# The place of the out-projection quarter in TensorE's attention step

### Which function is being tuned?

```python
for qs, qe in bounds:                      # blocks of 128 queries
    s = jnp.einsum('bqhcd,bkhcd->bhcqk', q[:, qs:qe], k[:, :qe]).astype(f32) * scale
    causal = jnp.arange(qe)[None, :] <= jnp.arange(qs, qe)[:, None]
    p = jax.nn.softmax(jnp.where(causal, s, MASK_VALUE), axis=-1)
    a = p[:, :, 0] - lam * p[:, :, 1]
    outs.append(jnp.einsum('bhqk,bkhv->bqhv', a.astype(v.dtype), v[:, :qe]))
o = rms_norm(jnp.concatenate(outs, axis=1), subln_g) * (1.0 - lam_init)
mixed = jnp.concatenate([y_ssm, y_rec, o], axis=-1)
h = h + mixed @ w_out[layer]
h = h + hier_moe(rms_norm(h, norm_ffn_g[layer]), ...)
```

### Which lines change?

The out-projection quarter of a step is issued directly after the logits of the step and ahead of its ring jobs. Nothing else is changed; the order on the other engines and all waits are as they were.

```diff
             for n in range(NSTEP):
                 if n < NJOB:
                     pe_logits(pe, n)
+                if n >= 6 and (n - 6) // 4 < NT:
+                    pe_out_quarter(pe, (n - 6) // 4, (n - 6) % 4)
                 while r < len(ring) and step_of(*ring[r][:2]) <= n:
                     pe_ring(pe, r)
                     r += 1
-                if n >= 6 and (n - 6) // 4 < NT:
-                    pe_out_quarter(pe, (n - 6) // 4, (n - 6) % 4)
```

### What did one profiled run look like?

How to read it: one execution, slowest core, us unless ns; L and a number is a source line. 1 busy time by engine, 2 the same in 40 slices (tenths; PEclk the granted TensorE clock), 3 DMA queues, 4 the chain that set the end, 5 groups by cost and what they waited for, 6 DMA issues and landing times.

```text
span 1482.3 us, 18076 instructions
## 1 busy us (share of the span) xinstructions
PE 1231.4 (83%) x5706; PEld 823.8 (56%) x5706; DVE 833.2 (56%) x1205; ACT 586.9 (40%) x906; POOL 317.7 (21%) x228
## 2 busy tenths in 40 slices
PE   4999999999752857799999994599987999999940
PEld 3545434445442846355555553487766777777730
DVE  4910004145556967564444324578865887888838
ACT  4101143000002222454433320477765776777723
POOL 0300000000002311001111120244434444444432
PEclk7899999999875555899999995699999999999975
DMA  7612020100202001400111136558798696766137
GB/s 257 227 57 86 0 73 0 57 0 0 29 2 61 2 1 44 157 2 15 43 43 71 44 136 247 214 201 315 249 341 316 221 329 253 265 224 227 45 102 280
DMA packets 77463, 194.13 MB, mean 131 GB/s; under 512 B 6592, under 2 KB 12224, under 8 KB 77264
## 3 DMA queue, kind: packets, MB, share of 16 engines
q1 hardware_dynamic: 63808, 148.32, 28.7%
q0 software_dynamic: 8064, 29.36, 5.8%
q10 hardware_dynamic: 5536, 15.73, 2.7%
HBM read 213.76 MB, written 35.67 MB: 168 GB/s over the span
## 4 chain that ended last, share of the span: by engine, by line
PE 59%; DVE 16%; ACT 7%; DMA 7%; issue 5%; POOL 3%; SPq 1%; ACTq 1%; DVEq 0%; POOLq 0%
PE ps L361 14%; PE ps L1780 12%; PE ps L357 8%; PE ps L1454 8%; DMA weights<-in_w_up 5%; ACT split L1823 4%; POOL split L1742 3%; PE ps L1404 2%; PE ps L1427 2%; DVE split L1877 2%; PE ps L1109 1%; DVE mem L1961 1%; PE ps L1421 1%; DVE mem L996 1%; PE ps L1089 1%
## 5 line engine op out<-in xcount | busy, mean ns | idle before, releaser
L1780 PE MATMUL ps<-split 128*128 128x512 f32 x1728 | 431.7, 405 | 37.5 <-DVE split L1877 30.8
L1780 PEld LDWEIGHTS ps<-split 128*128 128x128 f32 x1728 | 325.7, 193 | 126.3 <-DVE split L1877 30.1
L1823 ACT CAST split<-weights 128x1024 fp32r x288 | 294.5, 1051 | 138.9 <-PE ps L1780 75.7
L1877 DVE TENSOR_TENSOR split<-weights,split 128x1024 fp32r<-128x1024 f32 x216 | 281.2, 1353 | 107.5 <-ACT split L1823 107.5
L1742 POOL TENSOR_TENSOR split<-weights,split 128x1024 fp32r<-128x1024 f32 x72 | 187.0, 2597 | 255.0 <-ACT split L1823 255.0
L361 PE MATMUL ps<-mem 128*128 128x512 f32 (+1 forms) x576 | 213.9, 526 | 0.8 <-DVE mem L292 0.8
L361 PEld LDWEIGHTS ps<-mem 128*128 128x128 f32 x576 | 102.0, 196 | 108.2 <-issue 106.3
L357 PE MATMUL ps<-mem 128*128 128x512 f32 (+2 forms) x288 | 122.4, 582 | 0.0
L1454 PE MATMUL ps<-mem 128*128 128x512 f32 x256 | 118.2, 606 | 0.8 <-DVE mem L1299 0.8
L806 POOL TENSOR_TENSOR mem<-mem 128x512 f32<-128x512 f32 x24 | 31.5, 1316 | 374.9 <-ACT mem L882 342.6
L1271 DVE TENSOR_REDUCE sml<-ps 128x1 f32<-128x1040 f32 (+7 forms) x64 | 46.6, 770 | 85.1 <-PE ps L1404 85.1
(11 more groups left out here) (372 smaller groups left out, 1410.8 us busy)
## 6 DMA issues: line engine op xcount, KB each, us to landing
weights<-in_w_gate SPq DMA_DIRECT2D x25, 2048.0 KB, 9.3
weights<-in_w_up SPq DMA_DIRECT2D x25, 2048.0 KB, 14.2
weights<-in_w_down SPq DMA_DIRECT2D x25, 2048.0 KB, 8.0
ye_d<-par ACTq DMA_DIRECT2D x24, 512.0 KB, 7.4
mem<-in_x SPq DMA_DIRECT2D x16, 512.0 KB, 4.1
ye_d<-mem POOLq DMA_DIRECT2D x16, 512.0 KB, 10.8
mem<-in_w_in SPq DMA_DIRECT2D x4, 2048.0 KB, 8.2
mem<-in_w_out SPq DMA_DIRECT2D x1, 4096.0 KB, 14.1
```

Of the source, the lines that this page charges most:

```text
L1780: mm = nc.tensor.matmul(ps[:, bank + h, :], x, w[place % RING][:, 512 * h:512 * h + 512], start=(k == 0 and p_ == 0), stop=(k == n - 1 and ...
L1823: nc.scalar.copy(WH[place % RING], raw(kind, k, q)).then_inc(wh_ready, 1)
L1877: nc.vector.tensor_tensor(WL[place % RING], raw(kind, k, q), WH[place % RING].bitcast(F32), ALU.subtract).then_inc(wl_dve, 1)
```

### What were the times without the change?

| | before |
|---|---|
| time, median of three runs | 1480.84 us |
| profiled execution, its time and its span | 1484.15 us, 1482.3 us |
| busy over the span: TensorE, VectorE, ScalarE, GpSimd | 83%, 56%, 40%, 21% |
| out-projection quarters, L1454 | 118.2 us in 256 passes (two a product), from 662.8 to 890.9 us |
| TensorE busy in the windows from 640 to 880 us | 17.7 to 20.0 of every 20 us |
| granted clock in the same windows | 1.00, but 0.91 from 720 to 740 us |

### Faster or slower?

Run time went up by 2.4%.

The changed kernel takes 1517.62 us (median of four runs, 1516.08 to 1518.95) against 1481.45 us before: ratio 1.0242, 95% interval 1.0224 to 1.0260, 36.2 us slower. The span of the profiled execution is 1514.9 us. The difference arises in attention: from the first logits to the start of the last residual addition the trace has 277.6 us before (614.5 to 892.1) and 313.8 us after (613.3 to 927.1), 36.2 us more. That this equals the difference of the medians is chance. The spans of the two profiled executions differ by 32.6 us, because outside the stage the profiled execution of the kernel before took 3.6 us longer; at 1484.15 us it was slower than its median.

A forecast was written before the change was run, and what follows sets the result against it. The prediction took TensorE to bound the attention stage from step 6 on. Its terms, 21 + 1.5 + 3 - 2.2 = 23 us more, gave 1503.5 us, range 1494 to 1511.

The forecast's parts named there:

- the forecast wait: TensorE ahead of each tile's first quarter, for VectorE's residual addition: 21 us at six tile changes, 1.5 us more at the seventh.
- the term for the clock: Granted clock in attention: nearly full, so idling earns little; the sum has no time for it.
- The late exponentials: Transposes come 3.4 us later, ScalarE's exponentials behind them; next logits wait some 0.5 us in six or seven steps: 3 us.
- What was to be given back: Transposes' 1.2 us of waits for the combine and about 1 us at the tail, 2.2 us off the sum.
- The waits for the two banks: TensorE's waits for ring slots in attention, 7.1 us, were to stay.
- The way to a faster kernel, 1471.5 us: VectorE's residual done when logits end, no new wait, transposes' slots free: 1.2 + 7.1 + 1 us less; faster 3%.

### Why the prediction missed: the wait was right, the clock was left out

The prediction was 1503.5 us with a range of 1494 to 1511; measured were 1517.62 us, so 36 us more instead of 23. The direction held, and so did the forecast wait, in its size too. What failed is the term for the clock, which was put at nothing and measured about 11 us.

**The main cause, as predicted: TensorE stands still ahead of a tile's first quarter, for the residual addition.** The quarter overwrites two banks that VectorE still reads, and VectorE adds the residual only after two maxima and the means of the same step. Forecast were 21 us at six tile changes and 1.5 us more than before at the seventh. The trace has 4.14, 3.76, 3.50, 3.23, 2.96, 2.70 and 2.22 us, 22.5 us in all, against 0.8 us before, which stood at the first tile change; so 21.7 us were added. With the residual addition put first in VectorE's step and TensorE's order left as changed, the wait was gone and the kernel took 1485.42 us against 1480.79 us before the change: 31.6 of the 36.2 us hang on this wait and on what follows from it.

**The step that failed: that idling costs only its own length.** The prediction looked at the granted clock, found it nearly full, and took from this that idle time earns little; it did not ask what idle time does to a clock that is full. At six of the seven waits it fell to half speed (0.50, 1.2 GHz), and the quarters that followed took 5.37 to 6.47 us instead of 3.68 us. All seven together took 12.3 us more than at the full clock, where the kernel before lost 1.7 us in one quarter: 10.6 us that the sum had at nothing. In the sum of 3 us windows, each times the clock missing in it, the loss from 657 us to the end of the stage rose from 1.7 to 13.7 us; a part of this fell into the waits themselves and cost nothing. That the standstill brings the falls on was tested: with needless products put into it, as many as fitted, the falls at the seven places vanished and the kernel took 1510.61 us, 7.0 us less, though two falls came elsewhere. The Trainium skill, "TensorE: Matmul & The Clock Gate", section "HAM oscillation — how this bites in real kernels", describes this pattern for waits for DMA: a wait between groups of products that sends the clock down each time round. Here the wait is for VectorE, and this trace agrees six times in seven.

The trace before the change already held such a case, ahead of the windows from 640 to 880 us whose clock is nearly full. In its first steps the logits of 1040 keys wait twice for ScalarE's exponentials (timeline of the kernel before: start us, us, idle before):

```profile
614.68 2.02 PE L1404 MATMUL ps<-mem 64*128 64x400 f32 x12
620.50 0.40 PE L1399 MATMUL ps<-con 128*128 128x128 bf16 x2 [3.80 <-ACT mem L1329]
620.83 3.84 PE L1404 MATMUL ps<-mem 64*128 64x400 f32 x12
...
629.57 0.29 PE L1399 MATMUL ps<-con 128*128 128x128 bf16 x2 [2.90 <-ACT mem L1329]
629.78 3.69 PE L1404 MATMUL ps<-mem 64*128 64x400 f32 x12
```

The same 12 passes take 2.02 us, and 3.84 and 3.69 us behind waits of 3.80 and 2.90 us; the granted clock is 0.50 from 621 to 624 and from 630 to 633 us.

**The late exponentials: right in size.** Forecast were 3 us, because the transposes, and behind them ScalarE's exponentials, start a quarter later. The waits of logits, router product and third quarter for ScalarE rose by 1.7, 0.8 and 1.4 us, 3.9 us. The forecast named only the first of these, in six or seven steps; it came in five, and the other two made up the size by luck.

**What was to be given back came only in part.** The waits of transposes for the combine went from 1.2 to 1.0 us, not to zero: three of the four lie in steps without a quarter ahead. The last quarter did get ahead of the last-but-one group of transposes, which in the trace before stood in front of it for 0.9 us (887.01 to 887.88 us). The waits for the two banks that transposes and products with V use in turn stayed at 7.1 us, as forecast.

**The way to a faster kernel, 1471.5 us,** which the prediction named as its strongest rival, needed VectorE to be done with the residual when the logits end. In VectorE's order the residual stands behind the maxima of these logits, so the wait could not vanish.

**The order by itself** is not free either. With VectorE's residual put first and no standstill it cost 4.6 us (ratio 1.0035, 1.0021 to 1.0049); with only the first quarter left in its old place and three moved, 11.1 us (1.0070, 1.0053 to 1.0086), of which the trace names 7 to 8 us: 4.4 us of small waits, and 3.4 us more of missing clock in its two falls. Why the second arrangement is worse than the first by 6 us stays partly open. Moving the first quarter alone cost 31.1 us.

### What carries over to other kernels?

Work that waits for another engine's last step belongs behind work that doesn't: before moving a product ahead of others, look up what it waits for, and when in the same step the other engine gets there; if the move is wanted, move the other engine's step too. Price a new standstill of TensorE by its length and by what runs at half clock after it: here 22 us of standstill brought about 11 us on top. A full granted clock in the trace before doesn't say that it stays full once gaps are added; look up what it did behind the gaps that the trace already has.

### What was not expected of the hardware?

Adding products made the kernel faster: 7.0 us less with the standstill filled, and the step shown fell from 15.76 to 12.89 us.

The clock also fell where TensorE hadn't stood still for more than 1.0 us. In the kernel before, the only fall between 657 us and the end of attention comes behind the router's narrow products (timeline, start us, us; then the windows, as above, with the granted clock as the third number from the end):

```profile
733.64 1.96 PE L1441 MATMUL ps<-mem 128*128 128x20 f32 x16
735.45 5.38 PE L1454 MATMUL ps<-mem 128*128 128x512 f32 x8
```

```profile
735.00:738.00 3.00, 3.00 (x9) 1.50 (x9) 2.31 (x2) 1.22 (x3) 2.53 (x4) 0.60 0.43 175
738.00:741.00 3.00, 3.00 (x10) 1.29 (x10) 0.00 (x0) 0.00 (x0) 0.03 (x1) 0.83 0.00 0
```

The quarter there takes 5.38 us. The falls at 738 and 806 us with the residual first, at 745 and 853 us with the filler, and at 769 and 883 us with three quarters early also come in or behind router products of 20 columns, which in other tiles are followed by no fall. Whether narrow products bring the falls about was not tested.
